# One PSUM map for both kinds of attention heads, and scaling, transposes and values one step sooner

**Profiler page.** One profiled execution on the slowest core, in us unless ns is written; L12 is line 12 of the kernel. 1 busy time (PEld: TensorE's weight loads), 2 busy tenths in 40 slices (PEclk: granted clock), 3 DMA queues, 4 the chain that ended last, 5 costly groups with the idle time before them and its releaser, 6 DMA issues.

```text
span 2169.8 us, 31846 instructions
## 1 busy us (share of the span) xinstructions
PE 1847.7 (85%) x13406; PEld 968.8 (45%) x13406; DVE 568.8 (26%) x1239; ACT 344.9 (16%) x751; POOL 265.2 (12%) x376
## 2 busy tenths in 40 slices
PE   5999987899939999999998799789949777777772
PEld 2876545685533444444443686458533222222220
DVE  2311246563241111111110321566251110110101
ACT  2200025462210000000000310356120000000001
POOL 1000014100001111111111000330001110111101
PEclk9999978799959999999999899799969999999996
DMA  9235770001228999999998612000238999999995
GB/s 358 101 117 201 290 314 29 1 1 59 101 100 328 383 394 396 389 396 396 390 395 310 240 59 97 20 1 2 78 116 323 397 400 398 404 403 396 404 410 188
DMA packets 86165, 530.88 MB, mean 245 GB/s; under 512 B 11780, under 2 KB 14112, under 8 KB 27424
## 3 DMA queue, kind: packets, MB, share of 16 engines
q1 hardware_dynamic: 65952, 480.28, 55.1%
q0 software_dynamic: 17488, 48.51, 7.8%
q10 hardware_dynamic: 2608, 0.35, 0.1%
HBM read 506.03 MB, written 23.07 MB: 244 GB/s over the span
## 4 chain that ended last, share of the span: by engine, by line
PE 65%; DMA 22%; DVE 5%; ACT 3%; issue 1%; SPq 1%; POOL 0%; ACTq 0%; DVEq 0%; POOLq 0%
PE psum L1191 15%; DMA ring<-in_w_down 11%; DMA ring<-in_w_gate 8%; PE psum L1194 7%; PE psum L1124 6%; PE psum L935 5%; PE psum L899 5%; PE psum L1021 5%; PE psum L979 5%; PE psum L1185 4%; PE psum L1076 3%; PE psum L1047 2%; ACT arena L763 2%; DVE smx L1419 2%; PE psum L854 2%
## 5 line engine op out<-in xcount | busy, mean ns | idle before, releaser
L1185 PE MATMUL psum<-ring,arena 128*64 128x512 f32 x1536 | 375.5, 618 | 104.3 <-DMA ring<-in_w_gate 54.6
L1191 PE MATMUL psum<-ring,arena 128*32 128x512 f32 x3072 | 404.0, 598 | 4.3 <-DVE arena L1557 2.2
L1185 PEld LDWEIGHTS psum<-ring,arena 128*64 128x64 f32 x1536 | 100.1, 139 | 356.7 <-issue 177.1
L1194 PE MATMUL psum<-ring,arena 128*32 128x256 f32 x3072 | 237.5, 381 | 0.0
L1194 PEld LDWEIGHTS psum<-ring,arena 128*32 128x32 f32 x3072 | 100.3, 111 | 232.5 <-issue 232.5
L818 ACT ACTIVATE arena<-psum 128x768 f32<-128x768 f32 (+1 forms) x32 | 22.5, 704 | 1006.3 <-PE psum L1194 517.4
L1021 PE MATMUL psum<-arena 64*128 64x256 f32 (+3 forms) x640 | 122.1, 507 | 40.5 <-ACT arena L763 38.8
L763 ACT ACTIVATE arena<-psum,smx 128x768 f32<-128x768 f32 (+4 forms) x160 | 119.6, 750 | 223.7 <-DVE smx L1419 223.6
L1419 DVE TENSOR_REDUCE smx<-psum 128x1 f32<-128x768 f32 (+4 forms) x160 | 120.7, 760 | 110.1 <-PE psum L1021 56.8
L1578 DVE SCALAR_TENSOR_TENSOR arena<-psum,gcur,arena 128x512 f32<-128x512 f32 x32 | 24.0, 751 | 456.4 <-PE psum L1194 231.0
L554 POOL TENSOR_SCALAR arena<-arena,smx 128x768 f32<-128x768 f32 (+1 forms) x40 | 77.9, 1947 | 508.6 <-DVE smx L1447 508.5
(11 more groups left out here) (224 smaller groups left out, 1590.2 us busy)
## 6 DMA issues: line engine op xcount, KB each, us to landing
ring<-in_w_gate SPq DMA_DIRECT2D x128, 1024.0 KB, 5.0
ring<-in_w_up SPq DMA_DIRECT2D x128, 1024.0 KB, 24.2
ring<-in_w_down SPq DMA_DIRECT2D x128, 1024.0 KB, 29.5
ring<-in_w_ada SPq DMA_DIRECT2D x48, 1024.0 KB, 6.3
ring<-in_w_in SPq DMA_DIRECT2D x18, 1024.0 KB, 21.3
ring<-in_w_out SPq DMA_DIRECT2D x8, 1024.0 KB
arena<-residual POOLq DMA_DIRECT2D x14, 512.0 KB, 5.7
residual<-arena POOLq DMA_DIRECT2D x10, 512.0 KB, 2.9
```

The lines of the kernel that those rows point to most:

```text
L1185: ins = mm(psum[64 * n:64 * n + 64, b * 512:(b + 1) * 512], lhs(k), w[:, n * 512:(n + 1) * 512], start=k == 0, stop=k == KD - 1)
L1191: ins = mm(psum[r0:r0 + 32, b * 512:(b + 1) * 512], lhs(k)[:, 32 * g:32 * g + 32], w[:, n * 512:(n + 1) * 512], start=k == 0, stop=k == KD ...
L1194: ins = mm(psum[32 * j:32 * j + 32, (b + 1) * 512:(b + 1) * 512 + 256], lhs_c(k), w[:, j * 256:(j + 1) * 256], start=k == 0, stop=k == KD - 1)
```

**Starting point.**

| what | value |
|---|---|
| device time, median | 2169.56 us |
| the profiled execution's own time | 2171.58 us |
| its span | 2169.8 us |
| TensorE busy / VectorE / ScalarE / GpSimd | 1847.7 / 568.8 / 344.9 / 265.2 us |
| mean granted clock of TensorE | 0.933 |
| L1021, score matmuls: busy, idle before them | 122.1, 40.5 us (38.8 of it until ScalarE L763) |
| L1419, row maxima | 120.7 us, 760 ns each |
| L763, exponentials | 119.6 us, 750 ns each |
| L554, GpSimd scaling of the first map | 77.9 us, 1947 ns each |
| L1047, transposes | 79.1 us, 292 ns each |

**Computes.**

```python
# windowed heads (8 heads of 64): a block of 128 queries sees 256 context keys, its own block
# of keys and the blocks beside it, and a sink logit
s = concatenate([s_ctx, where(|q - k| <= 128, s_loc, -1e30), sink])
ya = softmax(s)[..., :-1] @ v
# differential heads (4 heads, two score maps of depth 32 each): all 768 keys,
# or the 256 context keys for context queries
p = softmax(einsum('bqhjd,bkhjd->bhjqk', q * d ** -0.5, K))
yd = (p[:, :, 0] - lam * p[:, :, 1]) @ V
yd = rmsnorm(yd, subln) * (1 - lam_init)
```

**Change tried.** D steps now use the same PSUM map as W steps: two score buffers (banks 0 to 3), transposes in banks 4 and 5 (for W steps banks 4 to 6), and the values in bank 7. The score matmuls of a D step now wait for both exponentials of the step before, instead of its first only; the transposes of a D step no longer wait for the copy-out of values. On VectorE the scaling comes one step sooner (`i - 1` instead of `i - 2`), as do the transposes and values on TensorE, the copies of transposes on ScalarE, and the copy-out of values. The D copy-out now stands behind the scaling in VectorE's loop instead of ahead of it. Each loop has one iteration fewer.

```diff
@@ -313,13 +313,13 @@
         return steps
 
     def scores_at(st, x):
-        return 1024 * ((2 * st.i + x) % 3 if st.kind == "D" else x)
+        return 1024 * x
 
     def turned_at(st, x):
-        return 3072 if st.kind == "D" else 2048 + x * st.keys
+        return 2048 + x * st.keys
 
     def values_at(st):
-        return 3840 if st.kind == "D" else 3584
+        return 3584
 
     SUMS_AT, GAIN_AT = 2, 5
 
@@ -764,12 +764,12 @@
                                bias=smx[:, 0, u % 8:u % 8 + 1], accum_out=smx[:, 1, u % 8:u % 8 + 1]
                                ).then_inc(L["exp"], 1)
 
-            for i in range(len(steps) + 3):
+            for i in range(len(steps) + 2):
                 if i < len(steps):
                     exponent(steps[i], 0)
                     exponent(steps[i], 1)
-                if i >= 3:
-                    st = steps[i - 3]
+                if i >= 2:
+                    st = steps[i - 2]
                     act.wait_ge(*L("T", st.i + 1))
                     if reader_before(l, st.i):
                         act.wait_ge(*L("AV", reader_before(l, st.i)))
@@ -778,7 +778,7 @@
                         ins = act.activation(PT[buf][:, 0:n, :],
                                              psum[:, at:at + n * P].rearrange("p (a m) -> p a m", a=n), ACT.Copy)
                     ins.then_inc(L["c4"], 1)
-                    if i >= 5 and sums_here(l, steps[i - 5]):
+                    if i >= 4 and sums_here(l, steps[i - 4]):
                         act.wait_ge(*L("dss", 1))
                         act.activation(dms[:, 1, 0:nq(l)], dms[:, 0, 0:nq(l)], ACT.Sqrt, bias=eps[:]).then_inc(L["drt"], 1)
 
@@ -997,7 +997,7 @@
             def scores(st):
 
                 if st.i:
-                    pe.wait_ge(*L("exp", 2 * st.i - (st.kind == "D")))
+                    pe.wait_ge(*L("exp", 2 * st.i))
                 near = st.blocks[NC:] if st.kind == "W" else []
                 t0 = near[0] * P if near else 0
                 if st.kind == "D":
@@ -1039,8 +1039,6 @@
                 pe.wait_ge(*L("scaled", st.i + 1))
                 if st.i:
                     pe.wait_ge(*L("c4", st.i))
-                if st.kind == "D" and st.i >= 2:
-                    pe.wait_ge(*L("mix", st.i // 2))
                 for x in range(len(st.pt)):
                     at = turned_at(st, x)
                     for m in range(len(st.blocks)):
@@ -1080,15 +1078,15 @@
             pe.wait_ge(*L("cy", 2))
             pe.wait_ge(*L("kde", NB))
             pe.wait_ge(*L("qde", nq(l)))
-            for i in range(len(steps) + 4):
+            for i in range(len(steps) + 3):
                 if i < len(steps):
                     scores(steps[i])
-                if i >= 4 and steps[i - 4].closes and steps[i - 4].kind == "D":
-                    values(steps[i - 4])
-                if 3 <= i < len(steps) + 3:
-                    turn(steps[i - 3])
-                if i >= 4 and steps[i - 4].kind == "W":
-                    values(steps[i - 4])
+                if i >= 3 and steps[i - 3].closes and steps[i - 3].kind == "D":
+                    values(steps[i - 3])
+                if 2 <= i < len(steps) + 2:
+                    turn(steps[i - 2])
+                if i >= 3 and steps[i - 3].kind == "W":
+                    values(steps[i - 3])
 
             pe.wait_ge(*L("mix", 6 * nq(l)))
             for r in range(1 if last else 2):
@@ -1432,10 +1430,10 @@
                 dve.tensor_copy(mixc(6 + st.n // 2 if st.kind == "D" else st.n)[:, toks(st.b)], psum[:, a0:a0 + P]
                                 ).then_inc(L["mix"], 1)
 
-            for i in range(len(steps) + 5):
-                if i >= 5 and steps[i - 5].kind == "W":
-                    mixed(steps[i - 5])
-                if i >= 7 and sums_here(l, steps[i - 7]):
+            for i in range(len(steps) + 4):
+                if i >= 4 and steps[i - 4].kind == "W":
+                    mixed(steps[i - 4])
+                if i >= 6 and sums_here(l, steps[i - 6]):
                     dve.wait_ge(*L("drt", 1))
                     dve.reciprocal(dms[:, 2, 0:nq(l)], dms[:, 1, 0:nq(l)]).then_inc(L["dsr"], 1)
                 if i < len(steps):
@@ -1453,10 +1451,8 @@
                     dve.wait_ge(*L("rc", st.i + 1))
                     r = smx[:, 2, u + 1:u + 2]
                     tt(r, r, nlam[:, l:l + 1], ALU.mult).then_inc(L["rl"], 1)
-                if i >= 4 and i - 4 < len(steps) and steps[i - 4].closes and steps[i - 4].kind == "D":
-                    mixed(steps[i - 4])
-                if 2 <= i < len(steps) + 2:
-                    st = steps[i - 2]
+                if 1 <= i <= len(steps):
+                    st = steps[i - 1]
                     u = 2 * st.i % 8
                     p0, p1 = prob[u][:, 0:st.keys], prob[u + 1][:, 0:st.keys]
                     if st.kind == "D":
@@ -1467,6 +1463,8 @@
                         dve.wait_ge(*L("rc", st.i + 1))
                         ts(p0, p0, smx[:, 2, u:u + 1], None, ALU.mult)
                         ts(p1, p1, smx[:, 2, u + 1:u + 2], None, ALU.mult).then_inc(L["scaled"], 1)
+                if i >= 3 and i - 3 < len(steps) and steps[i - 3].closes and steps[i - 3].kind == "D":
+                    mixed(steps[i - 3])
             for r in range(1 if last else 2):
                 dve.wait_ge(*L("gx", r + 1))
                 dve.tensor_copy(g1row[r], bank(4 + 2 * r, D)).then_inc(L["gxe"], 1)
```

**Effect.** Slower: a run takes 0.6% more time than it did.

The changed kernel takes 2183.79 us (2180.94 to 2185.24) against 2169.56 us: 1.006 times as long, with a 95% interval of 1.0045 to 1.0075. That is 14.2 us slower, inside the range forecast and about twice the size of the step that was forecast (8 us). The profiled execution has a span of 2183.3 us, 13.5 us more than before, at a mean clock of 0.925 where it was 0.933.

A forecast was written before the change was run, and what follows sets the result against it. D steps were taken as bound by a loop between engines: scores, row maximum, exponentials, next scores. Terms 5 + 5 - 2 - 1.4, near +7 us, plus 1 us for the copy-out, gave 2177.5 us, range 2169 to 2185.

The forecast's parts named there:

- Slower, by the loop over both exponentials: D steps: waiting for the second exponential makes the loop 4.56 us against 4.19; slower by over 0.2% given 0.70.
- The D parts of both layers gain 5 us each: 768-key D steps: fifteen go from 69.7 to 74.8 us in layer 0, +5 us, and as much in layer 1.
- The eight context steps give back 2 us: 256-key D steps: two took 5.31 us, the new loop is about 2.4 us each, so some 2 us are saved.
- A shorter drain: End of each layer's attention: one iteration less to drain gives back about 0.7 us a layer.
- Steps of the windowed heads keep their pace: W steps: they keep their waits and offsets, so no term was added for them.
- 1 us for the copy-out behind the scaling: VectorE in D steps: the copy-out now stands ahead of the next maximum, adding 1 us.
- What was moved a step sooner lies beside the loop: D steps: TensorE needs about 4.0 us in its fuller step; GpSimd's 2.20 us and the joining just fit within 4.56.
- The wait of the transposes for the copy-out, which goes, lies beside the loop too: TensorE in D steps: dropping this wait was taken to lie beside the 4.56 us loop.
- All of it reaches the end: Whole kernel: the sum near +7 us reaches the end, as TensorE waits in attention and mostly no transfer runs there.

**Why the prediction was right, and where its steps missed.**

The forecast was 2177.5 us, within 2169 to 2185; the kernel took 2183.79. The main cause of the 14.2 us is the length of a D step (one block of queries, one differential head). With two score buffers the next scores wait for both exponentials of the step before, and a 768-key step takes 4.55 us at the full clock and 5.92 at the low one, where it took 4.19 on average and 4.99. With the new PSUM map and its waits alone, no work moved to another step, the kernel took 2189.25 us against 2167.77, and the two D parts 20.8 us more.

A second cause of nearly the same size lies hidden behind it. Scaling a step sooner puts GpSimd's 2.20 us and VectorE's 1.02 us of joining between the reciprocal and the next row maximum. With three score buffers kept and the work moved a step sooner, the kernel took 2185.30 us; with GpSimd's operation then cut from 768 to 256 columns it took 2165.26, 0.9981 times the kernel before. The same cut in the changed kernel brought nothing (2182.79 us). Two chains of nearly equal length meet at the same maximum, and shortening one of them leaves the step where it is.

Step by step:

- **Slower, by the loop over both exponentials.** Right, and to the hundredth at the full clock, in the steps that this loop holds: 4.56 us was forecast, 4.55 to 4.56 measured. At the low clock 5.9 was forecast and 5.92 measured.
- **The D parts of both layers gain 5 us each.** Mis-sized: 8.1 and 9.3 us. This is the term that missed most. Counted over fifteen intervals, layer 0 gained 7.2 us, and the sixteenth, which the forecast left out, added the 0.9 us of a low-clock step. Three intervals ran at 5.92 us, where four were forecast, but the forecast of 4.65 us for the others was too short: they averaged 4.93. The forecast took the dips of the clock as 0.1 us a step, and TensorE's need in its fuller step as 4.0 us, inside the loop of 4.56. That held at the full clock only. In the dips TensorE's own scores, values and transposes filled a fuller step to 5.2 to 5.4 us without a pause, and a step with scores at the low clock took 5.92.
- **The eight context steps give back 2 us.** Wrong in sign: they took 3.7 us more. The new loop was sized rightly (2.27 us where the clock was full, 2.4 forecast), but the 5.31 us for two steps that it was set against were a pair that still held values of 768-key steps; the pair one step later, without them, took 4.30, less than two of the new loops. So there was nothing to save: with the new PSUM map and its waits alone these steps took 22.1 us against 22.5. The 3.7 us more came with the step sooner. In the changed kernel 1.7 us of them lie in the first stretch, at the full clock, where the row maximum stood behind GpSimd's scaling and the joining of the last 768-key step (4.04 us in place of 2.36). The other 2.0 us lie where the clock was lower: a step held by the loop took 2.78 us at the low clock and 2.27 at the full one. The clock was granted at 0.57 to 0.72 over the context steps in the five kernels that scale, transpose and multiply by the values a step sooner, and at 0.75 to 0.85 in the three that do not. Whether the new order causes the lower clock is not settled, as these are single executions.
- **A shorter drain (the last steps, with no new ones behind them) gives back 0.7 us a layer.** Right in kind and too small: 1.5 and 2.3 us, the same in every kernel with the step sooner and in none without it.
- **Steps of the windowed heads keep their pace.** Right to within what single executions show: -2.3 and +1.5 us.
- **1 us for the copy-out behind the scaling.** Nothing of it showed: with the copy-out put back ahead of the scaling, the kernel took 2184.25 us.
- **What was moved a step sooner lies beside the loop, as GpSimd's 2.20 us and the joining fit just within it.** Right in the step read of the changed kernel, where the two chains met 0.07 us apart. But "just within" should have been read as a second bound: it meant that the map was not the only thing to blame, and that no repair of the map alone would have helped.
- **The wait of the transposes for the copy-out, which goes, lies beside the loop too.** Not so beside a wait for both exponentials: with that wait added to the kernel before and this one kept, the kernel took 2216.73 us; with the new PSUM map, which drops it, 2189.25.
- **All of it reaches the end.** Nearly: 16.5 us in attention, 13.5 in the span.

The clock belongs to the account as rows show it. In the stretches of D steps the granted clock was 0.75 before and 0.74 and 0.72 after: it moved between its two levels, 1.2 and 2.4 GHz, while TensorE was busy 77% of the time before and 73% after. With nothing changed but the wait, for both exponentials instead of the first, the D part of layer 1 ran at 0.54 and a step with values took 7.6 us. The Trainium skill says on the page "TensorE: Matmul & The Clock Gate", Part 1, that the lower clock is the default and that activity releases it. These stretches agree with it in direction, since the longer waits went with the lower clock, but no run here varied the clock by itself.

The Trainium skill's page "Perfetto Trace Analysis", section "Identifying Performance Opportunities", reads a gap that repeats on the engine that should be full as a possible sign of too few buffers. TensorE's gap ahead of the D scores was 1.26 us with three buffers and 2.19 with two, which agrees. The third buffer, put back with the step sooner kept, brought the gap to 1.26 again and left the time at 2185.30 us: the gap named one of the two chains.

**What to carry to other kernels.**

When a pipeline's order and its buffers change at once, write down every loop that closes through the next step, with its length, and not only the longest: here scores, maxima and two exponentials make 4.56 us, and reciprocal, GpSimd, joining and maximum about 4.4. To move a slow engine's operation one step sooner saves a drain of 2 us a layer, but takes away the slack that hid its 2.20 us in every step. If taking out either half of a change brings nothing, suspect a second chain of the same length and shorten the two one at a time.

**What the runs showed of the hardware.**

GpSimd's scaling of 128x768 float32 by a per-partition scalar took 2.20 us, and 0.92 for 128x256; the same kind of operation on VectorE took 0.48 us for 128x512 and 0.34 for 128x256 in the W steps of the kernel before. The Trainium skill's page "GPSIMD Engine Reference", section 4.1, calls GpSimd roughly at line rate for operations with one input; by these rows it was about 2.7 times as long at 256 columns. From the two VectorE rows I estimate 0.6 us for 768 columns there, so the scaling on VectorE would be a shorter second chain; that was not tried.

A single extra wait cost far more than its own length: the wait for the second exponential alone took 49 us over 32 steps of 768 keys and 8 of 256. It lined up scores, values, copy-out and transposes of a step, and the granted clock of the D part fell from 0.75 to 0.54 in layer 1, where some 26 of the 49 us lie; in layer 0 it was 0.71, and the D part took 10 us more.

Beside attention's GpSimd operation on 128x1536 (2.91 us from 415.91 in the kernel before), one VectorE scaling of 128x512 that began at 416.13 took 2.97 us in place of 0.48, and so in both kernels and both layers (2.12 us beside 2.06 in layer 1). The two engines overlapped each time; no run moved them apart. VectorE's joining in the D steps was not lengthened so: at 342.81 it took 1.00 us beside GpSimd's scaling of 128x768 (341.98 to 344.18).
